# Latent attention heads: key squares by ScalarE from PSUM, key sums behind the first query product

**Profiler page.** One profiled execution on the slowest core, in us unless ns is written; L12 is line 12 of the kernel. 1 busy time (PEld: TensorE's weight loads), 2 busy tenths in 40 slices (PEclk: granted clock), 3 DMA queues, 4 the chain that ended last, 5 costly groups with the idle time before them and its releaser, 6 DMA issues.

```text
span 3258.7 us, 57483 instructions
## 1 busy us (share of the span) xinstructions
PE 3138.0 (96%) x20978; PEld 2472.2 (76%) x20978; DVE 1681.2 (52%) x2722; ACT 1033.4 (32%) x1860; POOL 1968.5 (60%) x2607
## 2 busy tenths in 40 slices
PE   7999999999999999999999999999999999999999
PEld 4767666678888886677778888877667778888887
DVE  4457777754553345525545644445551634555345
ACT  2153333321211113634443411123551536231112
POOL 4624333348688855254646888876336374898886
PEclk9999999999999999999999999999999999999999
DMA  5442111113233322022222333332113121333333
GB/s 213 143 161 60 42 41 47 41 54 117 69 97 97 99 74 71 27 66 65 65 66 72 91 97 97 97 92 83 40 35 90 45 84 46 94 94 97 97 97 97
DMA packets 70805, 265.42 MB, mean 81 GB/s; under 512 B 7744, under 2 KB 7872, under 8 KB 67520
## 3 DMA queue, kind: packets, MB, share of 16 engines
q1 hardware_dynamic: 68288, 257.59, 25.9%
q10 hardware_dynamic: 2304, 4.83, 0.4%
HBM read 260.29 MB, written 2.10 MB: 81 GB/s over the span
## 4 chain that ended last, share of the span: by engine, by line
PE 84%; DVE 9%; ACT 5%; issue 2%; DMA 1%; SPq 0%; DVEq 0%; ACTq 0%
PE psum_a L587 11%; PE psum_a L590 11%; PE psum_a L591 11%; PE psum_d L587 6%; PE psum_d L590 6%; PE psum_d L591 6%; PE psum_d L653 5%; PE psum_a L745 3%; PE psum_d L1119 2%; PE psum_d L848 2%; PE psum_a L775 2%; PE psum_a L779 2%; PE psum_a L778 2%; PE psum_a L616 1%; PE psum_a L619 1%
## 5 line engine op out<-in xcount | busy, mean ns | idle before, releaser
L3356 POOL TENSOR_TENSOR w_lo<-raw,w_hi 128x256 fp32r<-128x256 f32 x1736 | 1422.4, 850 | 36.2
L3350 POOL TENSOR_TENSOR mark<-mark 128x1 f32<-128x1 f32 x432 | 103.5, 240 | 1208.6 <-PE psum_a L587 610.8
L587 PE MATMUL psum_a<-h_hi,w_hi 128*128 128x512 f32 x1632 | 654.9, 401 | 6.2 <-ACT arena L1700 6.2
L591 PE MATMUL psum_a<-h_hi,w_lo 128*128 128x512 f32 x1632 | 636.9, 390 | 0.0
L590 PE MATMUL psum_a<-h_lo,w_hi 128*128 128x512 f32 x1632 | 636.9, 390 | 0.0
L3351 POOL TENSOR_SCALAR w_hi<-raw 128x1024 fp32r<-128x1024 f32 x434 | 460.9, 1062 | 33.1 <-DMA raw<-in_weights 33.1
L587 PEld LDWEIGHTS psum_a<-h_hi,w_hi 128*128 128x128 f32 x1632 | 306.6, 188 | 84.3 <-issue 11.0
L591 PEld LDWEIGHTS psum_a<-h_hi,w_lo 128*128 128x128 f32 x1632 | 306.8, 188 | 65.5
L590 PEld LDWEIGHTS psum_a<-h_lo,w_hi 128*128 128x128 f32 x1632 | 307.0, 188 | 61.5 <-issue 2.4
L587 PE MATMUL psum_d<-split,w_hi 128*128 128x512 f32 x848 | 329.9, 389 | 0.0
L590 PE MATMUL psum_d<-split,w_hi 128*128 128x512 f32 x848 | 329.9, 389 | 0.0
(11 more groups left out here) (374 smaller groups left out, 5272.9 us busy)
## 6 DMA issues: line engine op xcount, KB each, us to landing
raw<-in_weights SPq DMA_DIRECT2D x434, 512.0 KB, 3.6
plain<-in_ada SPq DMA_DIRECT2D x20, 1024.0 KB, 7.0
arena<-in_ada SPq DMA_DIRECT2D x4, 1024.0 KB, 16.8
x<-in_x SPq DMA_DIRECT2D x1, 2048.0 KB, 12.0
x<-in_x ACTq DMA_DIRECT2D x1, 2048.0 KB, 10.4
out<-x SPq DMA_DIRECT2D x8, 256.0 KB, 3.4
arena<-in_pe ACTq DMA_DIRECT2D x2, 512.0 KB, 3.8
const<-in_const ACTq DMA_DIRECT2D x1, 906.0 KB, 8.6
```

The costliest lines, as they stand in the source:

```text
L587: m = pe.eng.matmul(dst, wh, hi(t), start=t == 0, stop=False)
L591: m = pe.eng.matmul(dst, wl, hi(t), start=False, stop=t == k - 1)
L3350: eng.tensor_tensor(b.mark[:, 1:2], b.mark[:, 0:1], b.mark[:, 0:1], ALU.add)
L3356: m = eng.tensor_tensor(lo[:, part], b.raw[:, s, part], hi[:, part].bitcast(F32), ALU.subtract)
```

**Starting point.**

| what | before |
|---|---|
| time, median of 3 (lowest to highest) | 3263.35 us (3263.17 to 3270.22) |
| the profiled execution's own time | 3260.77 us |
| its span in the profile | 3258.7 us |
| TensorE matmul busy | 3138.0 us (96%) |
| VectorE busy | 1681.2 us (52%) |
| ScalarE busy | 1033.4 us (32%) |
| GpSimd busy | 1968.5 us (60%) |
| chain that ended last | PE 84%, DVE 9%, ACT 5%, issue 2% |

**Task.**

```python
q = (rms_norm_2(c_q, g_q_lora) @ w_uq).reshape(b, s, MLA_HEADS, MLA_NOPE + MLA_ROPE)
kv = (rms_norm_2(c_kv, g_kv_lora) @ w_ukv).reshape(b, s, MLA_HEADS, MLA_NOPE + MLA_V)
k_nope, v_mla = kv[..., :MLA_NOPE], kv[..., MLA_NOPE:]
k_rope = jnp.broadcast_to(k_r[:, :, None, :], (b, s, MLA_HEADS, MLA_ROPE))
k = rms_norm_2(jnp.concatenate([k_nope, k_rope], axis=-1), g_mla_k)
q = rms_norm_2(q, g_mla_q)
...
o_mla = mla_attention(q, k, v_mla).reshape(b, s, BRANCH_WIDTH)
```

**Change tried.** ScalarE no longer copies the lower head of a key bank into the arena: VectorE does, from the same bank. ScalarE copies the upper head, waits for VectorE's copy, and squares both heads of the bank in one activation of 128 rows; VectorE's four squares of 64 rows are gone. Each key bank's squares are summed by two matmuls on 64 rows each, with ones from the matching rows. On TensorE the key sums move from behind the four query products to behind the first one, and on ScalarE the root of the key sums moves to behind the first query bank.

```diff
-def pe_head_sums(pe, last, which, srcs, shared=None):
+def pe_head_sums(pe, last, which, srcs, shared=None, own=None):
...
     for g, src in enumerate(srcs):
-        m = pe.eng.matmul(tl.ps[32 * g:32 * g + 32], which[0:src.shape[0]], src, start=True, stop=shared is None)
+        m = pe.eng.matmul(tl.ps[32 * g:32 * g + 32], own[g] if own else which[0:src.shape[0]], src, start=True,
+                          stop=shared is None)
...
     for n in range(2):
-        pe_features(pe, "a", "uk", of(b.s_hi, b.s_lo, 2), 1)
-    tiles = [pe_features(pe, "a", "uq", of(b.s_hi, b.s_lo), 2) for _ in range(4)]
-    pe.eng.wait_ge(pe.sem["key_sq"], pe.due("key_sq", 4))
-    pe_head_sums(pe, None, ones, [b.L_HQ[0:NOPE, 4 + n] for n in range(4)], b.L_KRQ[0:MQ])
+        b.key_banks.append(pe_features(pe, "a", "uk", of(b.s_hi, b.s_lo, 2), 1).ps)
+    tiles = [pe_features(pe, "a", "uq", of(b.s_hi, b.s_lo), 2)]
+    pe.eng.wait_ge(pe.sem["key_sq"], pe.due("key_sq", 2))
+    pe_head_sums(pe, None, ones, [b.L_HQ[r, 4 + n] for n in range(2) for r in ROWS], b.L_KRQ[0:MQ],
+                 [b.ones[r, 0:32] for n in range(2) for r in ROWS])
+    tiles += [pe_features(pe, "a", "uq", of(b.s_hi, b.s_lo), 2) for _ in range(3)]
     v = pe_tokens(pe, "a", "uv", 2, of(b.s_hi, b.s_lo, 2), 1)
...
         ps = a.bank()
         a.eng.wait_ge(a.sem[a.last], a.own())
-        a.eng.activation(b.L_K[0:NOPE, 2 * n], ps[0:NOPE], ACT.Copy).then_inc(a.sem["key_raw"], a.up("key_raw"))
+        a.eng.sem_inc(a.sem["key_raw"], a.up("key_raw"))
+        a.eng.activation(b.L_K[0:NOPE, 2 * n + 1], ps[NOPE:2 * NOPE], ACT.Copy).then_inc(a.sem["act_step"], a.up("act_step"))
+        a.eng.wait_ge(a.sem["key_low"], a.due("key_low"))
         a.eng.wait_ge(a.sem[a.last], a.own())
-        a.eng.activation(b.L_K[0:NOPE, 2 * n + 1], ps[NOPE:2 * NOPE], ACT.Copy).then_inc(a.sem["free_a"], a.up("free_a"))
+        a.eng.activation(b.L_HQ[:, 4 + n], ps, ACT.Square).then_inc(a.sem["free_a"], a.up("free_a"))
         a.eng.wait_ge(a.sem[a.last], a.own())
-        a.eng.sem_inc(a.sem["key_raw"], a.up("key_raw"))
+        a.eng.sem_inc(a.sem["key_sq"], a.up("key_sq"))
     for n in range(4):
         act_twice(a, b.L_Q[:, n], b.L_HQ[:, n], MQ, b.col[:, 140:141])
-    act_head_root(a, b.L_ROWS[0][:, 1], P, MQ, "head_std")
+        if n == 0:
+            act_head_root(a, b.L_ROWS[0][:, 1], P, MQ, "head_std")
...
-    for n in range(4):
+    for n in range(2):
+        ps = b.key_banks.pop(0)
         v.eng.wait_ge(v.sem["key_raw"], v.due("key_raw"))
         v.eng.wait_ge(v.sem[v.last], v.own())
-        v.eng.tensor_tensor(b.L_HQ[0:NOPE, 4 + n], b.L_K[0:NOPE, n], b.L_K[0:NOPE, n], ALU.mult).then_inc(v.sem["key_sq"], v.up("key_sq"))
+        v.eng.tensor_copy(b.L_K[0:NOPE, 2 * n], ps[0:NOPE]).then_inc(v.sem["key_low"], v.up("key_low"))
     dve_head_inverse(v, b.L_ROWS[0][:, 1])
```

More of the change, by code:

```diff
@@ L391, in sb @@
             return ctx.enter_context(nc.sbuf_tensor(name, shape, dt))
-        self.cols, self.first_gate = cols, []
+        self.cols, self.first_gate, self.key_banks = cols, [], []
         self.raw = sb("raw", [P, RAW, TILES * P])
```

**Forecast.** It took ScalarE and TensorE to alternate in four stages, the values waiting for the bank that ScalarE's last step frees. About 7.2 us of later values plus 1.5 us for the clock: 3263.35 + 8.7 = 3272 us, range 3265.5 to 3281.

**After the run.** The edit hardly moved the run time (+0.21%).

| what | before | after |
|---|---|---|
| time, median | 3263.02 us | 3268.76 us |
| ratio, 95% interval | | 1.0021 [1.0014, 1.0027] |
| the profiled execution's own time | 3260.77 us | 3268.27 us |
| its span | 3258.7 us | 3266.5 us |
| TensorE matmul busy | 3138.0 us | 3139.5 us |

The medians are of 20 executions each. The kernel is 5.7 us slower. VectorE lost 10 us of work and ScalarE none, and neither shows in the time. Of the 7.8 us between the two profiled spans, 0.98 had already arisen ahead of the first of the four halves, where the two kernels do the same (its first key product starts at 1269.09 before and at 1270.07 after).

What follows compares the result with a forecast made beforehand.

Steps and rivals of the forecast that it cites:

- within 0.3%: Whole kernel: the change leaves the time within 0.3%, chance 0.52; slower by over 0.3% had 0.43.
- the step of 8.7 us: Whole kernel: the total slowdown added to 3263.35 us, from later values in four stages and a lower clock.
- ScalarE's work is not cut, and its last step frees the bank for the values: All four stages: two copies and two squares replace four copies; the values need the fourth bank, freed by ScalarE's last step.
- Nothing waits for long on VectorE: All four stages: VectorE loses four squares and gets two copies, but no engine waits long for it.
- The early root serves nobody: First rotation: the key root comes early, but the rotation sat 0.78 us idle for the turned queries, not its inverse.
- The rival: Each stage's end: the early inverse lets VectorE finish 1 us sooner, making 3259 us; faster by over 0.3% had chance 0.05.
- 1.9 us a first half, 1.6 us a second half, 7.2 in all: Start of the values in each layer's two stages: later by 1.9 and 1.6 us, about 7.2 us over four stages.
- the gap ahead of the key sums: TensorE, first stage: after the first query product it idles 1.5 us until the squares are there.
- What follows moves along: Behind the values: turning, key spread, rotations and the wait at the stage's end shift by the same delay.
- 1.5 us for the clock: Whole kernel: some 1.5 us more because the clock falls in TensorE's new gaps.

Runs made afterwards that it cites:

- the engines alone: The change's new split of copies and squares, with key sums and root left behind all four query products, against the kernel before: 3266.59 us, ratio 1.0015.
- the new order alone: The kernel before with only the key sums and root moved behind the first query product and first query bank: 3280.47 us, ratio 1.0053.

**Why the prediction was right in its direction, and too large.**

The prediction was 3272 us (3265.5 to 3281), with "within 0.3%" the likeliest; measured were 3268.76 us against 3263.02, a ratio of 1.0021 [1.0014, 1.0027]. The direction is right, the step of 8.7 us is too large against 5.7.

**The main cause.** The values start later in each of the four halves, because ScalarE, whose last step they wait for, is interrupted by new waits. With TensorE's gaps filled by products that nobody reads, in both kernels, so that the clock is full in all four halves of both, the values start 1.58, 1.26, 1.59 and 1.32 us later with the change, 5.75 in all, and nothing behind them takes that back. In the first halves it is mostly the place of the key sums: with the engines changed but the sums left behind all four query products the delay is 0.23 us, with the early sums 1.65. In the second halves it is the hand-over: with the engines alone the delay is already 1.23 us at the start of the values, since ScalarE waits 1.11 us for a VectorE that is still busy with the attention before; the early sums add only 0.15 us when the clock is full (13.61 against 13.46). They add so little because ScalarE's table load of 1.28 us, which stands ahead of the root in the second halves alone, then runs while TensorE does the sums: around the root ScalarE stands still for 0.22 us there, and for 0.73 and 0.87 in the first half. The two kinds of half weigh about the same: 3.17 us of the 5.75 in the first halves, 2.58 in the second.

**ScalarE's work is not cut, and its last step frees the bank for the values.** Right. ScalarE's busy time went from 1033.4 to 1033.6 us, and the values still wait for it (1.46 to 1.49 us in the four halves).

**Nothing waits for long on VectorE.** True of the first halves, where the two engines copy side by side. Wrong in the second ones, where ScalarE waits 1.11 us for VectorE's copy. With both of ScalarE's copies put ahead of that wait, and the sums left behind all four products, it is 0.41, and the values start 0.72 us sooner.

**The early root serves nobody.** Right. VectorE inverts it 3.3 us earlier (6.78 us after the half's first key product instead of 10.11), and the first rotation, which had waited 0.78 us for the turned queries, waits 4.20. The rival, an early inverse that ends each half 1 us sooner, for 3259 us, did not come about: VectorE was ready earlier, but TensorE's wait at the first half's end stayed (3.68 us for 3.71).

**1.9 us a first half, 1.6 us a second half, 7.2 in all.** These add up to 7.0. The mechanism was right for the first halves, and the size nearly so, 1.65 measured; the term that was too large is the gap ahead of the key sums, 1.5 us forecast and 0.98 measured. VectorE's copy runs beside ScalarE's, and the squares are ready 2.8 us after ScalarE's first copy starts, not 3.3. For the second halves the estimate was given without its cause; 1.3 us were measured at the full clock, by the hand-over, which the prediction had not counted there. That 1.6 came near it was luck. Together 5.75 instead of 7.2.

**"What follows moves along", and 1.5 us for the clock.** This is the step that failed, in both directions at once. Before, the granted clock from the values to the half's end was 0.91 of 2.4 GHz in layer one: a low stretch came behind the gap ahead of the values. After, it was 1.00 there, and in each of the four halves this stretch became shorter by 1.55 to 1.62 us, 6.31 in all. But the low level came elsewhere. In the second halves it came onto the key sums and the query products behind them (in layer one 3.40 us from the sums' start to the product behind them, against 1.99 in the first half). That makes 2.9 us of the measured delay of 8.93: with the gaps filled the values start at 13.61 and 13.84, not at 15.19 and 15.16. It also came onto the start of an attention: 1.70 us behind the second half of layer one, 1.60 behind the first half of layer two. Sum: 8.93 - 6.31 + 3.30 = 5.92, beside 5.7 by the medians. The clock's own part is 2.9 - 6.3 + 3.3, about nothing, where 1.5 us were put down for it, a term that was given without its working. That the clock alone made the difference is shown to be wrong: with the gaps of these halves filled the two kernels are 7.8 us apart (3253.90 and 3261.68 us).

The Trainium skill, page "TensorE: Matmul & The Clock Gate", Part 1, says that the low clock is the default state and that activity releases it. The traces agree: filled with products that nobody reads, the kernel before kept 1.00 in all four stretches of layer one and became 8.7 us faster.

**What stays open.** The medians alone do not part the two causes: the kernel with the engines alone took 3266.59 us, and its interval [1.0006, 1.0024] overlaps that of the whole change. The split rests on the starts in one profiled execution of each kernel; the delays agree between the two layers within 0.1 us, but for the second halves of the two kernels whose clock is low around the sums (2.96 and 2.65 with the change, 4.67 and 4.41 with the new order alone). Where the clock falls was read from one execution of each kernel too. And 7.8 us between the filled medians is more than the 5.75 found in the starts; of the profiled pair, 1.7 us had arisen ahead of the first half (first key product at 1269.92 and 1271.60), where the code is the same and the clock was not: from 30 to 60 us it was 1.00 in the one and 0.77 in the other. Whether the medians hold such a difference is not shown.

**What to carry to other kernels.**

A step that is moved earlier gains only if something waited for its result; here the consumer waited for another engine, and in the first halves the move put two waits into the one engine that had none. What that engine can do during a new wait decides its price: in the second halves a table load of 1.28 us filled it. Before moving work between engines, look at what the receiving engine is doing at that moment in each repetition: in the second halves VectorE was busy, and a 0.68 us copy cost a wait of 1.11. Compare kernels whose gaps differ at a clock that is the same in both, for example with idle products in the gaps, before a difference of some microseconds is put down to one cause.

**What the runs showed of the hardware.**

Two engines read one PSUM bank at the same time without slowing each other: VectorE's copy of the lower 64 rows (0.68 us from 1271.03) and ScalarE's of the upper 64 (0.60 from 1271.06) took what they take alone (ScalarE's copy was 0.59 before; in the second half, where VectorE copies after ScalarE, its copy took 0.68 too). The Trainium skill, page "Advanced Engine Details and Errata", Bank Collisions, says that TensorE, VectorE and ScalarE cannot access the same bank within the same partition on the same cycle. The two copies lie in different partitions, and the trace shows no conflict between them.

The granted clock fell to 1.2 GHz behind gaps on TensorE, and so on other work in each version: behind 1.12 us ahead of the values before, behind 2.73 us ahead of the key sums after. It did not fall behind each gap: with the engines alone, behind 1.38 us at the same place in the first half, the products of the values took 0.28 us, against 0.41 behind the 1.12 before. So the length of a gap alone does not tell where the clock falls. Filling these gaps with idle products made the kernel before 0.24% faster (0.9976 [0.9965, 0.9986]), which no part of the change did.
